# Row maxima of an mLSTM mixer: copied to all partitions by DMA in place of one-hot products

## The chip, the cores and the metric

The kernel runs on one core of a Trainium2 chip. The metric is the device time of one execution in microseconds, as the median of several runs. A core has a matrix engine (PE, TensorE), three engines for elementwise work (DVE, ACT, POOL) and sixteen DMA engines that are fed here mostly by the queue of the synchronisation engine (SP). SBUF is the on-chip memory of 128 partitions, PSUM the accumulators of PE (eight banks, `pb[0]` to `pb[7]`).

## The reference

The program is a two-layer encoder on 256 tokens of width 1024. Layer A is an mLSTM mixer and a mixture of experts (16 experts, 2 per token); layer B is a sliding-window attention and another mixture of experts. The change lies in the mixer of layer A. Per head (there are 4) it computes

```python
b = jnp.cumsum(logf, axis=-1)
d = jnp.where(tri, b[..., :, None] - b[..., None, :] + logi[..., None, :], -jnp.inf)
m_t = jnp.maximum(b + m[..., None], d.max(-1))
s = jnp.einsum('bhjd,bhsd->bhjs', q, k) * jnp.exp(d - m_t[..., None])
num = jnp.einsum('bhjs,bhsv->bhjv', s, v) + ...
den = s.sum(-1) + ...
h = num / jnp.maximum(jnp.abs(den), jnp.exp(-m_t))[..., None]
```

The kernel takes the 256 tokens of a head as one chunk. With a running maximum M over the tokens, the weight of key s for query j is exp(min(0, a_s - M_j)), where a_s is one number for each key and M_j one number for each query. Scores are laid out with keys on partitions and queries along the free axis, so a_s is a column (one number for each partition) and -M_j a row that every partition needs: the "row maxima" of the title.

## The kernel before

All weights pass once through a ring of 22 buffers in SBUF (`ring`, 1 MiB each: 128 partitions of 8 KB). Unit i goes to buffer i modulo 22. SP issues the loads in the order of use, and before it issues unit i (22 or more) it waits until the semaphore `freed` says that PE is done with unit i-22 (`free_slot`, L229). SP works in order: while it waits, nothing behind is issued. Units 0 to 3 hold the q and k weights, 4 to 7 v, 8 to 11 the output gate (U_O), 12 to 15 the output projection, 16 to 23 the gate-and-up weights of the first two experts, 24 and 25 the down weights of the first (L250), 26 to 29 the gate-and-up weights of the third, and so on.

PE's order in this mixer is written out by hand. It projects q and k (L496, into `pb[0]` to `pb[3]`, copied by ACT to `qkT` at L953), the eight gates (L503), and v (`project`, L444: 4 banks, copied by ACT at L964 to `val`). Meanwhile ACT and DVE make the gate rows in `lane`, which are 4 partitions (one for each head) of 256 numbers in `bufC`: `lane[4]` is -M (L1294), `lane[3]` is a. The last of them, L1295, signals `lanes_ready`.

Then PE waits for `lanes_ready` and for the four copies of v (`v_sb`), and runs the small turns (L515): four transposes that bring `lane[3]` and `lane[5]` to columns in `pb[4]`. After these come the one-hot products (L521): for each head a product of a one-hot column of `ident`, repeated over 128 columns, with `lane[4]`, which puts row -M of that head on all 128 partitions of a half of `pb[5]` or `pb[6]` and counts `m_bcast`. Then come the scores of the four heads (L527, L528, into `pb[0]` to `pb[3]`, `s_done`), and the first two of four output-gate projections (L530, L532).

DVE copies the small columns (L1297, L1298), waits for `m_bcast` and makes the exponents with two instructions for each head (L1304, L1305: row from PSUM plus column, minimum with 0, into `wts`, counted in `w_arg`). ACT takes the exponential (L969), POOL multiplies the diagonal blocks by a triangle (L369), DVE multiplies by the scores (L1310, `p_ready`). When `p_ready` is 4 and ACT has emptied `pb[7]` (`o_sb`, L973), PE computes the denominators (L541) and numerators (L547), then the third output-gate projection, the turns of the result (L394) and the output projection. The mixture of experts follows (L625 gate and up, L652 down).

Of the kernel before, what the change touches and what calls it, by code (L numbers as in the profile page):

```python
# [11 lines left out]
SEQ, D = 256, 1024  # L12
P = 128
# [3 lines left out]
M_HEADS, M_V = 4, 256  # L17
# [21 lines left out]
RING = 22  # L39
# [13 lines left out]
def build(nc, x, w_in_a, b_gates_a, mh_norm_a, w_out_a, w_kv_shared, w_q_b, sinks_b, w_out_b,  # L53
          w_router, b_router, w_gu, w_down, ln_g, ln_b, rope, out):
    ctx = ExitStack()
    with ctx:
        def sb(name, shape, dt=F32):
            return ctx.enter_context(nc.sbuf_tensor(name, shape, dt))

        def sem(name):  # L60
            return ctx.enter_context(nc.semaphore(name))


        ring = [sb(f"ring{n}", [P, 2, D]) for n in range(RING)]
        ident = sb("ident", [P, P])
# [10 lines left out]
        h = sb("h", [P, NT, D])  # L76
# [16 lines left out]
        qkT = bufA[:, :].rearrange("p (g n) -> p g n", g=8)  # L93
        gate_o = bufA[:, :].rearrange("p (t n) -> p t n", t=NT)
        val = bufB[:, :].rearrange("p (t n) -> p t n", t=NT)
        wts = bufC[:, :].rearrange("p (h n) -> p h n", h=M_HEADS)
        lane = [bufC[0:M_HEADS, n * SEQ:(n + 1) * SEQ] for n in range(6)]
        tanh_rows = bufC[0:GW, 0:SEQ]

# [56 lines left out]
        pb = [ctx.enter_context(nc.psum_tensor(f"pb{n}", [P, HALF], F32)) for n in range(8)]  # L156
# [13 lines left out]
        qk_sb = sem("qk_sb")  # L170
        gates_done, gates_read = sem("gates_done"), sem("gates_read")
        v_done, v_sb = sem("v_done"), sem("v_sb")
        lanes_ready = sem("lanes_ready")
        small_T, small_sb = sem("small_T"), sem("small_sb")
        m_bcast, s_done = sem("m_bcast"), sem("s_done")
        w_arg, w_exp, w_masked, p_ready = sem("w_arg"), sem("w_exp"), sem("w_masked"), sem("p_ready")
# [51 lines left out]
        def _(sp):  # L228
            def free_slot(i):  # L229

                if i >= RING:
                    sp.wait_ge(freed, i - RING + 1)
                if i == U_KV + RING:
                    sp.wait_ge(qT_done, 4)

            def load(i0, src):

                v = src.rearrange("(q p j) n -> p q j n", p=P, j=2)
                for q in range(src.shape[0] // 256):
                    buf, got = slot(i0 + q)  # L240
                    free_slot(i0 + q)
                    sp.dma_start(buf[:, :, :], v[:, q]).then_inc(got, 16)

            def load_down(i0, src):

                v = src.rearrange("(p q j) n -> p q j n", q=2, j=2)
                for q in range(2):
                    buf, got = slot(i0 + q)
                    free_slot(i0 + q)
                    sp.dma_start(buf[:, :, :], v[:, q]).then_inc(got, 16)  # L250

            def load_by_head(i0, src):

                v = src.rearrange("(k p) n -> p k n", p=P)
                for q in range(4):
                    buf, got = slot(i0 + q)
                    free_slot(i0 + q)
                    sp.dma_start(buf[:, :, :], v[:, 2 * q:2 * q + 2, :]).then_inc(got, 16)
# [120 lines left out]
        def _(pe):  # L379
            mm = nc.tensor.matmul  # L380
# [55 lines left out]
            def project(i0, t, c, bank, done, between={}, frees=False):  # L436


                for k in range(KC):
                    if k in between:  # L440
                        between[k]()
                    if t == 0 and c == 0 and k % 2 == 0:
                        need(i0 + k // 2)
                    last = mm(pb[bank][:, :], hT[:, k, t * P:(t + 1) * P],  # L444
                              slot(i0 + k // 2)[0][:, k % 2, c * HALF:(c + 1) * HALF], start=k == 0, stop=k == KC - 1)
                    if frees and k == 0:
                        last.then_inc(freed, 1)
                    if t == 1 and c == 1 and k in (1, 3, 5):
                        last.then_inc(freed, 1)
                last.then_inc(done, 1)  # L450
# [54 lines left out]
            for t, c, bank in ((0, 0, 5), (0, 1, 6), (1, 0, 7), (1, 1, 4)):  # L505
                if bank == 4:
                    pe.wait_ge(gates_read, 1)
                project(U_V, t, c, bank, v_done)

            pe.wait_ge(lanes_ready, 1)  # L510
            pe.wait_ge(v_sb, 4)
            for n, ln_no in enumerate((3, 5)):
# [4 lines left out]
                    if c == 0:  # L517
                        last.then_inc(freed, 1)
            last.then_inc(small_T, 1)
            for hd in range(M_HEADS):  # L520
                mm(pb[5 + hd // 2][:, (hd % 2) * SEQ:(hd % 2 + 1) * SEQ],  # L521
                   ident[0:M_HEADS, hd:hd + 1].to_broadcast([M_HEADS, P]), lane[4], start=True, stop=True
                   ).then_inc(m_bcast, 1)

            pe.wait_ge(qk_sb, 8)
            for hd in range(M_HEADS):
                mm(pb[hd][:, 0:SEQ], qkT[:, 4 + hd, 0:P], qkT[:, hd, :], start=True, stop=True)  # L527
                mm(pb[hd][:, SEQ:SEQ + P], qkT[:, 4 + hd, P:SEQ], qkT[:, hd, P:SEQ], start=True, stop=True  # L528
                   ).then_inc(s_done, 1)
            project(U_O, 0, 0, 7, o_done)  # L530
            pe.wait_ge(small_sb, 1)
            project(U_O, 0, 1, 4, o_done)  # L532
# [602 lines left out]
        def _(dve):  # L1135
# [162 lines left out]
            V.tensor_scalar(st[:, 8:16], pb[4][:, 8:16], 88.0, None, ALU.min).then_inc(d2a, 1)  # L1298
            dve.wait_ge(d2a, 2)
            dve.sem_inc(small_sb, 1)  # L1300
            dve.wait_ge(m_bcast, M_HEADS)
            for hd in range(M_HEADS):
                mb = pb[5 + hd // 2][:, (hd % 2) * SEQ:(hd % 2 + 1) * SEQ]
                V.tensor_scalar(wts[:, hd, 0:SEQ], mb, st[:, hd:hd + 1], 0.0, ALU.add, ALU.min).then_inc(w_arg, 1)  # L1304
                V.tensor_scalar(wts[:, hd, SEQ:SEQ + P], mb[:, P:SEQ], st[:, 4 + hd:5 + hd], 0.0, ALU.add, ALU.min  # L1305
                                ).then_inc(w_arg, 1)
# [314 lines left out]
            def take_out(n):  # L1621

                t, _, jj = SC_ORDER[n]
                dve.wait_ge(pv_done, (n + 1) // 2)
                V.tensor_copy(hT[:, 4 * jj:4 * jj + 4, t * P:(t + 1) * P],  # L1625
                              pb[SCB[t][0][jj]][:, :].rearrange("p (j n) -> p j n", j=4)).then_inc(outT_sb, 1)
# [46 lines left out]
```

## Time and profile before

| | |
|---|---|
| median of 3 runs | 685.37 us (684.06 to 685.81) |
| the profiled execution | 682.24 us, of it 680.5 us span from the first to the last instruction |
| mean granted TensorE clock | 0.993 of full speed |
| PE busy | 649.2 us, 95% of the span |
| DVE, ACT, POOL busy | 289.8, 147.1, 22.6 us |
| DMA | 231.43 MB, 340 GB/s over the span |

The profile is of one execution. Times in it are us from the first instruction. A matmul's busy time overlaps that of the next one, so a stretch of PE is read from the start of one group to the start of the next.

### The profile page before, as it was taken

Reading aid. Unit: us, or ns where it says so; the run is one execution under the profiler, and the core shown is the slowest. Engines: PE = TensorE matmul, PEld = TensorE weight load, DVE = VectorE, ACT = ScalarE, POOL = GpSimd, SP = SyncE. Lnnn points to the kernel's source line nnn. Section 1 sums busy time; section 2 is a strip of 40 time slices with the busy share of each in tenths; the row PEclk is TensorE's granted clock in tenths of the full one; section 3 lists DMA queues with packets and bytes.
Section 4 is the critical chain, followed back from the end, with each engine's and each line's share of the span. In section 5 each row is a group of like instructions: output and inputs, shape, how many; then the busy total and the mean of one; then the engine's idle time right before and its main releaser. Section 6 shows DMA issues by size and latency. Waiting matters only on the chain.

```text
span 680.5 us, 7169 instructions
## 1 busy us (share of the span) xinstructions
PE 649.2 (95%) x2750; PEld 289.3 (43%) x2750; DVE 289.8 (43%) x768; ACT 147.1 (22%) x331; POOL 22.6 (3%) x41
## 2 busy tenths in 40 slices
PE   5999999999999999999979998999999999999983
PEld 4864564564333333333324454556333333333321
DVE  0001303367435354353545245467453535436356
ACT  1003244131121121211222032333021121021212
POOL 2040100000000000000000011200000000000000
PEclk9999999999999999999999989999999999999998
DMA  8999914254999999999999980915999999999991
GB/s 318 387 403 322 425 73 145 102 184 185 423 422 421 419 421 423 422 417 423 421 417 412 421 344 1 371 40 209 385 422 419 421 421 422 420 421 422 420 394 64
DMA packets 41431, 231.43 MB, mean 340 GB/s; under 512 B 10153, under 2 KB 10153, under 8 KB 15794
## 3 DMA queue, kind: packets, MB, share of 16 engines
q1 hardware_dynamic: 36960, 230.72, 83.1%
q10 hardware_dynamic: 4434, 0.21, 0.4%
q8 instruction: 24, 0.39, 0.2%
q14 instruction: 13, 0.11, 0.0%
HBM read 229.87 MB, written 1.05 MB: 339 GB/s over the span
## 4 chain that ended last, share of the span: by engine, by line
PE 84%; DMA 9%; DVE 3%; ACT 1%; SPq 1%; issue 1%; POOL 0%; POOLq 0%; DVEq 0%; ACTq 0%
PE pb L625 28%; PE pb L444 19%; PE pb L652 14%; DMA ring<-in_w_down 8%; PE pb L496 4%; PE pb L672 3%; PE pb L794 2%; PE pb L602 2%; PE pb L394 1%; PE pb L401 1%; PE pb L581 1%; PE pb L604 1%; DMA h<-in_x 1%; PE pb L412 1%; PE pb L834 1%; PE pb L547 1%
## 5 line engine op out<-in xcount | busy, mean ns | idle before, releaser
L444 PE MATMUL pb<-ring,hT 128*128 128x512 f32 x320 | 144.0, 601 | 0.8 <-DVE hT L1625 0.8
L652 PE MATMUL pb<-ring,bufC 128*64 128x512 f32 x512 | 117.0, 597 | 4.9 <-DVE bufA L1437 2.7
L625 PE MATMUL pb<-ring,hT 128*64 128x512 f32 x512 | 114.0, 593 | 1.0 <-DMA ring<-in_w_gu 1.0
L625 PE MATMUL pb<-ring,bufB 128*64 128x512 f32 x512 | 113.2, 593 | 0.0
L1411 DVE STREAM_TRANSPOSE bufC<-bufC 32x128 f32<-32x128 f32 x256 | 103.0, 403 | 3.8
L1437 DVE COPY bufA<-pb 32x512 f32<-32x512 f32 x64 | 43.7, 682 | 122.9 <-PE pb L652 121.9
L444 PEld LDWEIGHTS pb<-ring,hT 128*128 128x128 f32 x320 | 59.6, 192 | 68.8 <-issue 66.9
L625 PEld LDWEIGHTS pb<-ring,hT 128*64 128x64 f32 x512 | 36.1, 137 | 73.3 <-issue 69.2
L625 PEld LDWEIGHTS pb<-ring,bufB 128*64 128x64 f32 x512 | 36.2, 137 | 71.8 <-issue 70.0
L652 PEld LDWEIGHTS pb<-ring,bufC 128*64 128x64 f32 x512 | 35.0, 136 | 72.8 <-issue 68.1
L1020 ACT ACTIVATE bufA<-pb 32x512 f32<-32x512 f32 x64 | 37.8, 590 | 115.9 <-PE pb L652 115.1
L1025 ACT ACTIVATE bufC<-pb 128x256 f32<-128x256 f32 x32 | 12.3, 384 | 190.7 <-PE pb L625 190.7
L1420 DVE TENSOR_TENSOR bufC<-bufC,pb 128x256 f32<-128x256 f32 x32 | 13.5, 421 | 81.5 <-ACT bufC L1025 81.5
L672 PE MATMUL pb<-bufA,v_shift 128*128 128x512 f32 x64 | 29.5, 604 | 1.7 <-DVE bufA L1437 1.7
L496 PE MATMUL pb<-hT,ring 128*128 128x256 f32 x128 | 29.8, 398 | 0.0
L496 PEld LDWEIGHTS pb<-hT,ring 128*128 128x128 f32 x128 | 25.7, 202 | 3.9
L672 PEld LDWEIGHTS pb<-bufA,v_shift 128*128 128x128 f32 x64 | 11.5, 189 | 19.8 <-issue 19.8
L375 POOL TENSOR_TENSOR bufA<-bufA,st 128x512 f32<-128x512 f32 x8 | 8.1, 1039 | 351.7 <-DVE st L1614 351.7
L394 PE MATMUL pb<-ident,h 128*128 128x128 f32 x64 | 11.4, 321 | 7.4 <-DMA h<-in_x 7.4
L602 PEld LDWEIGHTS pb<-bufC,h 128*128 128x128 f32 x96 | 12.4, 208 | 9.7 <-issue 9.7
L794 PE MATMUL pb<-ring,hT 128*128 128x512 f32 x32 | 14.2, 595 | 1.1 <-ACT hT L923 1.1
L602 PE MATMUL pb<-bufC,h 128*128 128x128 f32 x96 | 14.7, 296 | 0.0
(239 smaller groups left out, 423.7 us busy)
## 6 DMA issues: line engine op xcount, KB each, us to landing
ring<-in_w_gu SPq DMA_DIRECT2D x128, 1024.0 KB, 23.1
ring<-in_w_down SPq DMA_DIRECT2D x64, 1024.0 KB, 24.8
ring<-in_w_in_a SPq DMA_DIRECT2D x12, 1024.0 KB, 18.0
ring<-in_w_out_a SPq DMA_DIRECT2D x4, 1024.0 KB, 21.1
ring<-in_w_q_b SPq DMA_DIRECT2D x4, 1024.0 KB, 22.6
ring<-in_w_out_b SPq DMA_DIRECT2D x4, 1024.0 KB, 24.1
ring<-in_w_kv_shared SPq DMA_DIRECT2D x2, 1024.0 KB, 29.0
h<-in_x SPq DMA_DIRECT2D x4, 256.0 KB, 5.3
```

What stands on the lines that cost most here:

```text
L394: last = nc.tensor.transpose(pb[bank0 + 2 * t + j][:, kk * P:(kk + 1) * P], rows_of(src, t, k), ident[:, :])
L444: last = mm(pb[bank][:, :], hT[:, k, t * P:(t + 1) * P], slot(i0 + k // 2)[0][:, k % 2, c * HALF:(c + 1) * HALF], start=k == 0, stop=k == ...
L496: last = mm(pb[g // 2][:, (g % 2) * SEQ:(g % 2 + 1) * SEQ], slot(U_QK + k // 2)[0][:, k % 2, g * P:(g + 1) * P], hT[:, k, :], start=k == 0 ...
L602: last = nc.tensor.transpose(to, rows_of(h, t, k), table)
L625: last = mm(pb[0][c * 64:(c + 1) * 64, :].rearrange("p (a n) -> p a n", a=2), xe[m % 2][:, k, g * SLOTS:(g + 1) * SLOTS], slot(u_gu(l, u) ...
L652: last = mm(pb[2][c * 64:(c + 1) * 64, :], heT[u == EXPERTS - 1][:, (2 * hf + j) * 64:(2 * hf + j + 1) * 64], w[:, j, c * HALF:(c + 1) * H ...
L672: ins = mm(pb[4 + 2 * t + c][:, :], back[:, t * P:(t + 1) * P], ye[t][:, c * HALF:(c + 1) * HALF], start=False, stop=m == QUADS - 1, skip_ ...
L794: last = mm(pb[4 + t][:, :], hT[:, k, t * P:(t + 1) * P], kvw[:, k % 4, :], start=k == 0, stop=k == KC - 1)
L1020: A(ye[t][g * BLOCK:(g + 1) * BLOCK, HALF:2 * HALF], pb[2][64 + t * BLOCK:64 + (t + 1) * BLOCK, :], ACT.Copy).then_inc(y_sb[t], 1)
L1411: last = V.transpose(heT[to][q_out:q_out + 32, :].rearrange("p (k s) -> p k s", k=FC)[:, :, t * BLOCK:(t + 1) * BLOCK], act_g[n][q_in:q_in ...
L1420: V.tensor_tensor(act_g[u % 2], act_g[u % 2], pb[0][:, 256:512], ALU.mult).then_inc(he_ready, 1)
L1437: V.tensor_copy(ye[t][g * BLOCK:(g + 1) * BLOCK, 0:HALF], pb[2][t * BLOCK:(t + 1) * BLOCK, :]).then_inc(y_sb[t], 1)
```

## The change

The one-hot products are taken out. In their place SP, when it comes to unit 25 (whose buffer is `ring[3]`, free after the q and k projection), waits for `lanes_ready` and issues four transfers inside SBUF: each reads one partition of `lane[4]` (1 KB) and writes it to all 128 partitions of a quarter of the first half of `ring[3]`. It then waits until DVE has made all exponents (`w_arg` 8), and only then loads unit 25 into that buffer and goes on with its list. DVE reads the rows from `ring[3]` in place of PSUM. The scores move ahead of the small turns and of the wait for `lanes_ready` and `v_sb`.

```diff
+        m_rows = ring[3][:, 0, :].rearrange("p (h n) -> p h n", h=M_HEADS)
...
                 if i == U_KV + RING:
                     sp.wait_ge(qT_done, 4)
+                if i == 3 + RING:
+                    sp.wait_ge(lanes_ready, 1)
+                    for hd in range(M_HEADS):
+                        sp.dma_start(m_rows[:, hd, :], lane[4][hd:hd + 1, :].rearrange("p (o n) -> p o n", o=1).to_broadcast([1, P, SEQ])).then_inc(m_bcast, 16)
+                    sp.wait_ge(w_arg, 2 * M_HEADS)
...
+            pe.wait_ge(qk_sb, 8)
+            for hd in range(M_HEADS):
+                mm(pb[hd][:, 0:SEQ], qkT[:, 4 + hd, 0:P], qkT[:, hd, :], start=True, stop=True)
+                mm(pb[hd][:, SEQ:SEQ + P], qkT[:, 4 + hd, P:SEQ], qkT[:, hd, P:SEQ], start=True, stop=True
+                   ).then_inc(s_done, 1)
             pe.wait_ge(lanes_ready, 1)
             pe.wait_ge(v_sb, 4)
             for n, ln_no in enumerate((3, 5)):
...
             last.then_inc(small_T, 1)
-            for hd in range(M_HEADS):
-                mm(pb[5 + hd // 2][:, (hd % 2) * SEQ:(hd % 2 + 1) * SEQ],
-                   ident[0:M_HEADS, hd:hd + 1].to_broadcast([M_HEADS, P]), lane[4], start=True, stop=True
-                   ).then_inc(m_bcast, 1)
-
-            pe.wait_ge(qk_sb, 8)
-            for hd in range(M_HEADS):
-                mm(pb[hd][:, 0:SEQ], qkT[:, 4 + hd, 0:P], qkT[:, hd, :], start=True, stop=True)
-                mm(pb[hd][:, SEQ:SEQ + P], qkT[:, 4 + hd, P:SEQ], qkT[:, hd, P:SEQ], start=True, stop=True
-                   ).then_inc(s_done, 1)
             project(U_O, 0, 0, 7, o_done)
...
-            dve.wait_ge(m_bcast, M_HEADS)
+            dve.wait_ge(m_bcast, 16 * M_HEADS)
             for hd in range(M_HEADS):
-                mb = pb[5 + hd // 2][:, (hd % 2) * SEQ:(hd % 2 + 1) * SEQ]
+                mb = m_rows[:, hd, :]
```

## Rows read from the trace of the kernel before

**Rows 1.** The page: PE's line; slices of 17 us, DMA share in tenths and GB/s.
```profile
PE 649.2 (95%) x2750; PEld 289.3 (43%) x2750; DVE 289.8 (43%) x768; ACT 147.1 (22%) x331; POOL 22.6 (3%) x41
...
DMA  8999914254999999999999980915999999999991
GB/s 318 387 403 322 425 73 145 102 184 185 423 422 421 419 421 423 422 417 423 421 417 412 421 344 1 371 40 209 385 422 419 421 421 422 420 421 422 420 394 64
```
**Rows 2.** The page: the chain that ended last, by engine.
```profile
PE 84%; DMA 9%; DVE 3%; ACT 1%; SPq 1%; issue 1%; POOL 0%; POOLq 0%; DVEq 0%; ACTq 0%
```
**Rows 3.** Timeline of PE, 44 to 110 us: start, length, line, count, [idle before].
```profile
44.71 27.73 PE L444 MATMUL pb<-ring,hT 128*128 128x512 f32 x64
73.22 0.38 PE L515 MATMUL pb<-ident,bufC 4*128 4x4 f32 x4 [0.78 <-ACT bufB L964]
73.46 1.97 PE L521 MATMUL pb<-bufC,ident 4*128 4x256 f32 x8
75.36 0.70 PE L527 MATMUL pb<-bufA 128*128 128x256 f32 x2
...
78.08 13.90 PE L444 MATMUL pb<-ring,hT 128*128 128x512 f32 x32
91.82 2.73 PE L541 MATMUL pb<-misc,bufC 128*128 128x1 f32 x24
```
**Rows 4.** Timeline of DVE: gate rows, first exponent instruction, last product with scores.
```profile
59.26 0.28 DVE L1294 TENSOR_SCALAR bufC<-bufC 4x256 f32<-4x256 f32 x1
59.47 0.41 DVE L1295 TENSOR_TENSOR bufC<-bufC 4x256 f32<-4x256 f32 x1
...
75.47 0.48 DVE L1304 TENSOR_SCALAR bufC<-pb,st 128x256 f32<-128x256 f32 x1 [1.47 <-PE pb L521]
...
80.31 0.56 DVE L1310 TENSOR_TENSOR bufC<-bufC,pb 128x384 f32<-128x384 f32 x1 [0.27 <-POOL bufC L369]
```
**Rows 5.** Timeline of SP's queue: start, time to issue, line, transfer, count.
```profile
63.26 0.91 SPq L250 DMA_DIRECT2D ring<-in_w_down  x2
67.32 6.45 SPq L242 DMA_DIRECT2D ring<-in_w_gu  x4
110.89 2.04 SPq L250 DMA_DIRECT2D ring<-in_w_down  x2
...
163.39 5.48 SPq L242 DMA_DIRECT2D ring<-in_w_gu  x4
```
**Rows 6.** Timeline of PE near the end of the first mixture of experts.
```profile
341.55 1.94 PE L625 MATMUL pb<-ring,hT 128*64 128x512 f32 x8 [0.56 <-DMA ring<-in_w_gu]
```
**Rows 7.** DMA issues, 63.2 to 63.5 us (unit 24): KB, us from issue to landing.
```profile
ring<-in_w_down SPq DMA_DIRECT2D x1, 1024.0 KB, 13.6
```
**Rows 8.** Windows: busy by engine, granted PE clock, DMA share, GB/s.
```profile
60.00:62.00 2.00, 2.00 (x6) 0.80 (x6) 0.00 (x0) 0.00 (x0) 0.00 (x0) 1.00 0.81 75
70.00:72.00 2.00, 2.00 (x6) 0.76 (x4) 0.00 (x0) 0.00 (x0) 0.00 (x0) 1.00 0.99 418
```
**Rows 9.** Timeline of ACT: four exponentials, then the first sigmoid with its table.
```profile
76.24 2.47 ACT L969 ACTIVATE bufC<-bufC 128x384 f32<-128x384 f32 x4 [1.65 <-DVE bufC L1305]
85.20 1.28 ACT L973 ACT_TABLE_LOAD   x1 [6.48 <-PE pb L444]
86.49 0.60 ACT L973 ACTIVATE bufA<-pb 128x512 f32<-128x512 f32 x1
```
**Rows 10.** Windows: where PE's clock fell, in layer B (columns as in rows 8).
```profile
400.00:405.00 5.00, 5.00 (x25) 2.99 (x23) 4.55 (x17) 3.09 (x18) 0.00 (x0) 0.66 0.93 388
```
**Rows 11.** Timeline of PE in that stretch.
```profile
398.71 2.98 PE L834 MATMUL pb<-bufC,bufB 64*128 64x64 f32 x32 [0.96 <-ACT bufB L1109]
401.63 6.87 PE L444 MATMUL pb<-ring,hT 128*128 128x512 f32 x12
```

## The prediction, made before the changed kernel was run

> **What bounds the kernel now.** I read the page first. PE is busy 95% of the span [rows 1] and holds 84% of the chain that ended last [rows 2], so a stretch of the mixer costs time if PE stands in it. The slices show DMA at about 421 GB/s in the expert stages and mostly idle from 85 to 153 us (slices 6 to 9), where the ring is full [rows 1].
>
> The second view is PE's timeline. V is projected until 44.71 + 27.73 = 72.44; PE then stands 0.78 us for ACT's last copy of v, runs the small turns from 73.22, the one-hot products from 73.46, the scores from 75.36 and the output gates from 78.08. The denominators follow at 91.82 without idle time [rows 3]. So the chain exponent, exponential, mask, product (DVE, ACT, POOL, DVE) is hidden now: it runs from 75.47 to 80.31 + 0.56 = 80.87 [rows 4] under two output-gate projections, and has 91.82 - 80.87 = 11 us to spare.
>
> The third view asks whether a shift of PE here reaches the end. SP's loads follow PE through `freed`: at 110.89 it issues the next load only as PE lets go of output-gate weights, and at 163.39 the loads behind the first expert [rows 5]. From then on DMA is saturated [rows 1] and PE has to wait for it only near the stage's end, 0.56 us at 341.55 [rows 6]. Since the saturated stretch starts when PE frees its first buffers, it shifts with PE, and I carry every shift at 90 us to the end in full.
>
> **The change part by part.**
>
> *Removed from PE:* the one-hot products, 75.36 - 73.46 = 1.90 us. *Moved:* the scores, 78.08 - 75.36 = 2.72 us, now directly behind v, so that ACT's last copy is made under them and the idle 0.78 us go. From 72.44 to the output gates PE now takes 78.08 - 72.44 = 5.64 us [rows 3]; afterwards 2.72 + 0.24 (small turns, 73.46 - 73.22) = 2.96. That is 2.68 us less. The scores need `qkT` and `pb[0]` to `pb[3]`, which were finished before v was. The output gates then start at 75.40 and end 13.74 later (91.82 - 78.08), at 89.14. That is when the denominators could start.
>
> *Added:* four transfers, and with them a term that the trace of before doesn't have. Start: SP reaches unit 25 right behind unit 24, at about 63.7 [rows 5]; `lanes_ready` came at 59.47 + 0.41 = 59.9 [rows 4], so that wait is free. Issue costs about half a microsecond each (0.91 for two) on a queue that next stood until 67.32 anyway [rows 5]. But the rows queue behind the weights already issued. Unit 24, issued at 63.26, landed 13.6 us later, at 76.9 [rows 7]; DMA moves 418 GB/s then [rows 8]. So the rows can't land before 76.9, although they are ready at 60.
>
> Size: 4 x 128 x 1 KB = 524,288 bytes. No row shows a transfer within SBUF, so I bound its time. If all sixteen engines work as on weights, 421 GB/s [rows 1], it takes 1.25 us. If what one partition can give is one sixteenth of this, 26.3 GB/s, it takes 19.9 us. In the loads each of sixteen engines carries a sixteenth of the bytes, to its part of 128 partitions; nothing in the trace moves more than 26.3 GB/s through a sixteenth of the partitions. Here one partition at a time, all within the first four, has to give every byte. And the rate does depend on the shape of a transfer: at 60 to 62 us, with the small column loads under way, the engines are 81% busy and move 75 GB/s [rows 8]. I take the slow end, 19.9 us, and keep the other for the range: the rows land at 96.8.
>
> The Trainium skill (SBUF — State Buffer, "Door 1: The DMA port swizzle") says that DMA reaches SBUF by sixteen ports, that partitions 0 to 3 share one, and gives 27.6 GB/s for a transfer over these four; by that the rows would take 19.0 us and land at 95.9, and the estimate would be 696.4. The same page ("Summary: rules for kernel authors") says to reckon 436 GB/s for SBUF to SBUF; by that 1.2 us, and the first rival's time below. No row here shows either.
>
> *The chain behind it:* before, 5.4 us passed from the first exponent to the last product (75.47 to 80.87) [rows 4]. The exponents now read SBUF. The only such instruction in the rows, L1294, took 0.28 us, against 0.48 from PSUM [rows 4] (though on 4 partitions); only the first pair counts, as ACT and POOL set the pace behind it. I take 0.2 off: 5.2 us. The last product ends at 96.8 + 5.2 = 102.0. ACT has to finish the exponentials (2.47 us) before it loads the sigmoid's table (1.28) for `o_sb` [rows 9]; with 0.6 for the sigmoid that ends at about 96.8 + 0.8 + 2.5 + 1.9 = 102.0 too. PE restarts at 102.0 in place of 91.82: +10.2 us. The 2.68 us gained lie inside the idle time (89.14 to 102) and are worth nothing.
>
> *The clock:* an idle PE may come back slower. In layer B, after 0.96 us of idle time and a run of small products, the granted clock stood at 0.66 on average over 5 us (part of them at 1.2 in place of 2.4 GHz), and twelve matmuls of the kind that takes 13.74 / 32 = 0.43 us lasted 6.87 us in place of 5.2: 1.7 us more [rows 3, 10, 11]. Between 0 and 3.4 (twice that) I take 1.7.
>
> *SP held back:* behind the wait for `w_arg` stand the loads of units 25 to 29, 5 MB or 12.5 us of DMA. They would go out at about 99 and land by 113. Nothing needs them before the first expert, whose loads behind show at 163.39, and the load after them waited until 110.89 for PE, who is itself later [rows 5]; DMA is idle there [rows 1]. Cost: nothing. If that cover were gone, each microsecond of it would count.
>
> Sum: +10.2 + 1.7 = +11.9 us. Against the profiled execution: 682.24 + 11.9 = 694.1 (span 680.5 to 692.4). The median of the runs, 685.37, lies 3.1 above that execution; the same difference gives 697.3.
>
> **The rivals.**
>
> *The copy spreads over all engines* (faster). The engines all share in the 512 packets, and if reading one partition is no limit the rows land at 76.9 + 1.25 = 78.1, or at 80.7 if they go at a third of that rate. The chain then ends at 83.3 to 85.9, ahead of 89.14. The gain of 2.68 stays whole: 682.7. For it speaks that DMA is used evenly in every load; against it that every load touches all partitions. It holds up to a landing at 89.14 - 5.2 = 83.9, 7.0 us for the rows, or 75 GB/s.
>
> *Two or three sixteenths* (about the same). At 53 to 75 GB/s the rows land at 83.9 to 86.8 and PE waits up to 2.9 us, which eats what was gained: 683 to 686. Break-even is at 91.82 - 5.2 = 86.6, or 54 GB/s, that is twice the share that I assume.
>
> *The single row is slower still*, for instance half a share, 13 GB/s: 39.9 us, PE restarts 20 us later than forecast, 717. Only if the four rows don't keep even one share busy.
>
> *The change doesn't do what it says*, because SP comes to unit 25 late: if the queue were blocked, the rows would land a few us later in each case. SP's 0.91 us for two loads at 63.26 [rows 5] speaks against it; it is in the range.
>
> **How the numbers follow.** One sixteenth: 0.58. All engines: 0.27. Two or three sixteenths: 0.10. Slower still: 0.05. The likeliest gives 697.3; its own range is 693.5 (no loss of clock, 695.6, and 2 us of spread between runs) to 704 (the row at three quarters of a share, 26.6 us in place of 19.9). To leave out no more than 2 in 10, the range has to reach the first rival: 682.0 to 704. About 0.3% (2.1 us) is what a measurement of this kernel can tell from no change. The rival's 2.68 us is just beyond that, so I put three quarters of its 0.27 on faster: with a little of the middle case 0.22; same 0.13; slower 0.65.
>
> **What would show it.** Right: on SP four issues at about 64 us; DVE's wait ahead of L1304 ended by a DMA at about 97; PE idle from 89 to 102 ahead of L541, with a lower granted clock behind it; the loads of 25 to 29 at about 99 with DMA idle before. The output gates start at 75.4 in any case. Wrong: rows that land within 7 us of unit 24, no idle time ahead of L541, and L541 at 89.1. Wrong in another way: PE late in the expert stages, waiting for units 25 to 29.

## The result and the profile after

The changed kernel takes 693.49 us (median of 4, 692.54 to 694.45) against 685.39 for the kernel before: a ratio of 1.0131, 95% interval 1.0112 to 1.0150, or 8.1 us slower. The profiled execution took 692.54 us, of it 690.6 us span; the mean granted clock is 0.984 (0.993 before). Line numbers of the kernel after differ a little: `project` is L450, the scores L518 and L519, the small turns L526, the denominators L542, the numerators L548, the four transfers L239.

PE first, with the start of each group, its length and the idle time before it.

```profile
43.16 27.73 PE L450 MATMUL pb<-ring,hT 128*128 128x512 f32 x64
70.73 0.59 PE L518 MATMUL pb<-bufA 128*128 128x256 f32 x2
...
73.44 0.41 PE L526 MATMUL pb<-ident,bufC 4*128 4x4 f32 x4
73.78 14.00 PE L450 MATMUL pb<-ring,hT 128*128 128x512 f32 x32
97.41 5.25 PE L542 MATMUL pb<-misc,bufC 128*128 128x1 f32 x24 [9.63 <-DVE bufC L1311]
102.53 8.18 PE L548 MATMUL pb<-bufB,bufC 128*128 128x256 f32 x24
110.54 0.60 PE L460 MATMUL pb<-rows,row_pick 73*128 73x512 bf16 x2
```

Against [rows 3]: from the start of v to the output gates there are now 73.78 - 43.16 = 30.62 us in place of 78.08 - 44.71 = 33.37, a gain of 2.75. Then PE stands for 9.63 us ahead of the denominators, where it didn't stand before; and denominators and numerators last from 97.41 to 110.54, 13.13 us, where they took 7.86 (91.82 to 99.68; the numerators before and the group behind them):

```profile
94.42 5.43 PE L547 MATMUL pb<-bufB,bufC 128*128 128x256 f32 x24
99.68 0.60 PE L454 MATMUL pb<-rows,row_pick 73*128 73x512 bf16 x2
```

What PE waited for shows on SP's queue and on DVE. In the SP rows the second column is the time to issue.

```profile
64.19 0.48 SPq L256 DMA_DIRECT2D ring<-in_w_down  x1
64.78 2.53 SPq L239 DMA_DIRECT2D ring<-bufC  x4
94.24 0.34 SPq L256 DMA_DIRECT2D ring<-in_w_down  x1
94.62 2.29 SPq L248 DMA_DIRECT2D ring<-in_w_gu  x4
121.75 2.04 SPq L256 DMA_DIRECT2D ring<-in_w_down  x2
```
```profile
74.08 0.17 DVE L1299 TENSOR_SCALAR st<-pb 128x8 f32<-128x8 f32 x1
91.89 0.35 DVE L1305 TENSOR_SCALAR bufC<-ring,st 128x256 f32<-128x256 f32 x1 [17.64 <-DMA ring<-bufC]
...
96.71 0.56 DVE L1311 TENSOR_TENSOR bufC<-bufC,pb 128x384 f32<-128x384 f32 x1 [0.27 <-POOL bufC L375]
```

The rows are issued from 64.78 and have all landed at 91.87. DVE could have started at 74.3 and waits 17.64 us for them. The windows of the same stretch (busy time of PE, PEld, DVE, ACT and POOL, granted clock, DMA share, GB/s) say why:

```profile
72.00:74.00 2.00, 2.00 (x15) 1.76 (x15) 0.12 (x1) 0.83 (x1) 0.00 (x0) 1.00 1.03 434
...
77.00:92.00 15.00, 10.78 (x26) 4.45 (x24) 0.11 (x1) 0.00 (x0) 0.00 (x0) 0.97 0.70 26
92.00:108.00 16.00, 10.59 (x37) 9.54 (x38) 6.37 (x20) 5.46 (x11) 3.53 (x8) 0.50 0.80 321
```

From 77 to 92 us the DMA engines are 70% busy and move 26 GB/s; at 72 to 74 us, on weights, it was 434. From 92 to 108 PE has half its clock, 1.2 in place of 2.4 GHz, which it fell to while it stood; that stretch covers the denominators and most of the numerators. The loads of units 25 to 29 run from 94 to 108 and are done when SP is let on at 121.75: holding them back cost nothing.

On the page, the chain that ended last names the new link. It runs back from the denominators through the transfers (`ring<-bufC`, 4%) into what SP had issued ahead of them: DMA has 12% (9% before, [rows 2]) and SP's queue 10% (1%), PE 71% (84%).

```profile
PE 71%; DMA 12%; SPq 10%; DVE 4%; ACT 1%; POOL 1%; issue 1%; POOLq 0%; DVEq 0%; ACTq 0%
PE pb L626 28%; PE pb L653 14%; PE pb L450 12%; DMA ring<-in_w_down 8%; SPq L248 5%; DMA ring<-bufC 4%; SPq L302 3%; PE pb L673 3%; PE pb L795 2%; PE pb L603 2%; PE pb L407 1%; PE pb L400 1%; PE pb L548 1%; PE pb L582 1%; PE pb L605 1%; PE pb L418 1%
```

### The profile page after: what moved, and what is told of

Same layout as the page of the kernel before. It is cut to its first block, busy times and chain, and to the rows that moved or that the text cites. A ratio compares the mean times of both kernels' runs of the same rounds, so it can differ in the third digit from the quotient of the medians.

```text
span 690.6 us, 7158 instructions
## 1 busy us (share of the span) xinstructions
PE 650.1 (94%) x2742; PEld 290.6 (42%) x2742; DVE 289.7 (42%) x768; ACT 146.7 (21%) x331; POOL 22.8 (3%) x41
## 4 chain that ended last, share of the span: by engine, by line
PE 71%; DMA 12%; SPq 10%; DVE 4%; ACT 1%; POOL 1%; issue 1%; POOLq 0%; DVEq 0%; ACTq 0%
PE pb L626 28%; PE pb L653 14%; PE pb L450 12%; DMA ring<-in_w_down 8%; SPq L248 5%; DMA ring<-bufC 4%; SPq L302 3%; PE pb L673 3%; PE pb L795 2%; PE pb L603 2%; PE pb L407 1%; PE pb L400 1%; PE pb L548 1%; PE pb L582 1%; PE pb L605 1%; PE pb L418 1%
## 5 line engine op out<-in xcount | busy, mean ns | idle before, releaser
L450 PE MATMUL pb<-ring,hT 128*128 128x512 f32 x320 | 142.7, 596 | 0.8 <-DVE hT L1626 0.8
L450 PEld LDWEIGHTS pb<-ring,hT 128*128 128x128 f32 x320 | 59.0, 190 | 67.9 <-issue 65.8
L400 PE MATMUL pb<-ident,h 128*128 128x128 f32 x64 | 11.1, 321 | 7.5 <-DMA h<-in_x 7.5
```

The lines of the kernel that those rows point to most:

```text
L450: last = mm(pb[bank][:, :], hT[:, k, t * P:(t + 1) * P], slot(i0 + k // 2)[0][:, k % 2, c * HALF:(c + 1) * HALF], start=k == 0, stop=k == ...
```

## The experiments

### Is it the source?

The first theory is that what one partition can give is a small share of DMA's rate. To test it the transfers keep their bytes, their packets and their place, and read elsewhere. Such a kernel leaves the row maxima out, so it tests the time and is no replacement:

```diff
-  sp.dma_start(m_rows[:, hd, :], lane[4][hd:hd + 1, :]....to_broadcast([1, P, SEQ]))
+  sp.dma_start(m_rows[:, hd, :], h[:, 0, hd * SEQ:(hd + 1) * SEQ])
```

> The changed kernel with one edit: each of the four transfers reads a quarter of the residual h from all 128 partitions, 1 KB from each, in place of one partition of lane[4] 128 times. Bytes, packets, place in the queue and waits are the same; the row maxima are left out, so the weights are computed from other numbers. Theory (one source partition gives about 27 GB/s): the rows land within 3 us of unit 24, PE has no idle time ahead of the denominators, time 685.4 - 2.7 = 682.7 us. Rival (512 packets of 1 KB, or the place behind the weights, are what is slow): they land about 15 us after unit 24's bytes as in the changed kernel, 693.5 us.

It took 680.57 us, 0.9936 of before (0.9914 to 0.9958). By DVE's timeline it starts on the rows at 78.84, and by PE's the denominators follow without idle time:

```profile
78.84 0.35 DVE L1305 TENSOR_SCALAR bufC<-ring,st 128x256 f32<-128x256 f32 x1 [2.50 <-DMA ring<-h]
```
```profile
75.86 14.00 PE L450 MATMUL pb<-ring,hT 128*128 128x512 f32 x32
89.70 2.73 PE L542 MATMUL pb<-misc,bufC 128*128 128x1 f32 x24
92.29 5.43 PE L548 MATMUL pb<-bufB,bufC 128*128 128x256 f32 x24
```

So 512 packets of 1 KB behind the weights are not slow; reading all of them from one partition is. The time is 2.1 us below the 682.7 expected; the section on the moved scores comes back to that. Two runs with four source partitions say what counts as "one":

```diff
+  h[0:4, 0, hd * SEQ:(hd + 1) * SEQ]....to_broadcast([4, P // 4, SEQ])      # sources 0, 1, 2, 3
+  h[0:16:4, 0, hd * SEQ:(hd + 1) * SEQ]....to_broadcast([4, P // 4, SEQ])   # sources 0, 4, 8, 12
```

> The changed kernel with each transfer reading four adjacent partitions (0 to 3) of h, each 32 times, in place of one partition of lane[4] 128 times; the row maxima are left out. Theory A (a group of adjacent partitions shares one way out): still about 27 GB/s, the four transfers take about 19 us, time about 693. Theory B (each partition gives 27 GB/s by itself): about 105 GB/s, 5 us, no idle time ahead of the denominators, 680.6.

> As the run with sources 0 to 3, but from partitions 0, 4, 8 and 12; the row maxima are left out. Theory A (what counts is the group of four partitions): four groups give four times the rate, 105 GB/s, the four transfers take about 5 us, 680.6 us. Theory B: the same 5 us. Theory C (how many partitions or which of them doesn't matter, a source that repeats is slow): 19 us, about 693.

They took 693.96 and 680.73 us, one execution each (684.20 for the kernel before on that chip). Windows of the first and of the second kernel (the last two columns are DMA share and GB/s):

```profile
78.00:80.00 2.00, 2.00 (x6) 0.95 (x5) 0.00 (x0) 0.00 (x0) 0.00 (x0) 1.00 0.21 26
```
```profile
78.00:80.00 2.00, 2.00 (x6) 0.81 (x5) 0.00 (x0) 0.00 (x0) 0.00 (x0) 1.00 0.27 96
```

About four of the sixteen engines work in each (shares 0.21 and 0.27). Four adjacent partitions give 26 GB/s together, no more than one partition did; four partitions that lie four apart give 96. Theory A stands and B and C fall: the limit sits at a group that holds at least partitions 0 to 3, at about 26 GB/s. Whether the 96 are the limit of four groups or of four engines, which carry 4 x 26.3 = 105 GB/s on weights, these runs don't tell. That is the Trainium skill's rule (SBUF — State Buffer, "Door 1: The DMA port swizzle": partitions 0 to 3 behind one port, 27.6 GB/s measured there), now seen for reads within SBUF.

### Can the rows be slow and harmless?

If the rate is fixed, the start isn't. The four rows were ready at 58.99 (58.58 + 0.41, L1296 of the kernel after), and SP got to them at 64.78, behind 5 MB of weights. Two kernels start them earlier, with the change otherwise whole:

```diff
+                if i == 20:
+                    sp.wait_ge(freed, 4)
+                    sp.wait_ge(lanes_ready, 1)
+                    ... the four transfers ...
                 if i == 3 + RING:
-                    sp.wait_ge(lanes_ready, 1)
-                    ... the four transfers ...
                     sp.wait_ge(w_arg, 2 * M_HEADS)
```

> The changed kernel with the four transfers issued ahead of unit 20 in place of ahead of unit 25, right after lanes_ready; the wait for w_arg stays ahead of unit 25. Theory (the rows need 19 us from one partition, but start at 60 in place of 74): they land at about 81, the chain ends at 86.5 ahead of the denominators at 89, no idle time, 682.7 us. Rival (the rows block units 20 to 29 in the same queue for 19 us and the loads then come late): DMA is still busy with unit 29 when PE frees the next buffers at 108, or PE waits for weights in the first experts, 685 us or more.

It took 680.31 us, 0.9931 of before (0.9912 to 0.9949): the rows go from 60.32 and DVE starts on them at 81.46. Timelines of DVE and of SP, and one window of this kernel:

```profile
81.46 0.35 DVE L1307 TENSOR_SCALAR bufC<-ring,st 128x256 f32<-128x256 f32 x1 [6.70 <-DMA ring<-bufC]
```
```profile
60.32 7.91 SPq L240 DMA_DIRECT2D ring<-bufC  x4
68.27 11.66 SPq L250 DMA_DIRECT2D ring<-in_w_gu  x4
79.98 4.21 SPq L258 DMA_DIRECT2D ring<-in_w_down  x2
84.23 1.86 SPq L250 DMA_DIRECT2D ring<-in_w_gu  x4
108.88 2.04 SPq L258 DMA_DIRECT2D ring<-in_w_down  x2
```
```profile
76.00:78.00 2.00, 2.00 (x6) 0.93 (x5) 0.00 (x0) 0.00 (x0) 0.00 (x0) 1.00 0.76 27
```

The rows do hold up the queue, as the rival says: the weights behind them wait and the rate is 26 to 28 GB/s from 64 to 78 us. But all ten loads then pass before SP is let on at 108.88, and over the whole run PE waits for weights 3.8 us, against 3.2 in the kernel before. The other kernel issues them from ACT's queue between its second and third copy of v:

```diff
+            act.wait_ge(freed, 4)
             ... the loop over the four copies of v ...
                 A(val[:, n // 2, ...], pb[bank][:, :], ACT.Copy).then_inc(v_sb, 1)
+                if n == 1:
+                    act.wait_ge(lanes_ready, 1)
+                    ... the four transfers, by act.dma_start; taken out of SP's list ...
```

> The changed kernel with the four transfers issued by ACT in its own queue right after lanes_ready, between its second and third copy of v, in place of SP's queue ahead of unit 25; SP only waits for w_arg ahead of unit 25. Theory (the rows need 19 us from one group of partitions wherever they are issued, and share the engines with the weights of units 20 to 24): they start at about 62 and land between 81 and 88, the denominators wait for at most 2 us, 680 to 683 us. Rival (weights in the other queue hold the rows back as they do in SP's): they land at 92 as in the changed kernel, 693.5.

It took 680.69 us, 0.9931 of before (0.9908 to 0.9953); DVE starts on the rows at 82.60. ACT's queue, DVE and one window of this kernel:

```profile
60.15 4.07 ACTq L967 DMA_DIRECT2D ring<-bufC  x4
```
```profile
82.60 0.35 DVE L1307 TENSOR_SCALAR bufC<-ring,st 128x256 f32<-128x256 f32 x1 [7.32 <-DMA ring<-bufC]
```
```profile
66.00:68.00 2.00, 2.00 (x6) 0.87 (x5) 0.00 (x0) 0.00 (x0) 0.00 (x0) 1.00 0.92 329
```

The rows take 82.60 - 60.15 = 22.45 us from the first issue, about as long as in SP's queue (81.46 - 60.32 = 21.1), but here weights go on beside them: DMA moves 329 GB/s from 66 to 68 us. The rival falls. Both kernels are faster than before, and both keep the slow source.

### What are the moved scores worth by themselves?

Only the order on PE is changed in the kernel before:

```diff
+            ... the scores of the four heads ...
             pe.wait_ge(lanes_ready, 1)
             pe.wait_ge(v_sb, 4)
             ... the small turns, the one-hot products ...
-            ... the scores of the four heads ...
```

> The kernel before with the scores moved ahead of the small turns and nothing else; one-hot products stay on PE and the rows stay in PSUM. Theory: the scores cover ACT's last copy of v, so the 0.78 us of idle time go, and the 1.90 us of the one-hot products stay: output gates start about 4.9 us after v ends (5.64 before), 684.6 us. Rival: the stall is not ACT's copy but something that moves with the small turns; then 685.4 us.

It took 681.67 us, 0.9951 (0.9929 to 0.9974). In its profile v starts at 44.23 and the output gates at 76.68: 32.45 us, 0.92 less than before, near the 0.78 that I expected.

```profile
44.23 27.73 PE L444 MATMUL pb<-ring,hT 128*128 128x512 f32 x64
...
76.68 14.00 PE L444 MATMUL pb<-ring,hT 128*128 128x512 f32 x32
```

Two things follow. First, the larger part of what the two early kernels gain comes with the scores alone. What the transfers add is that the one-hot products leave PE: by the profiles another 32.45 - 30.62 = 1.83 us, by the medians 681.67 - 680.31 = 1.4 us, which the spread of the runs (679.36 to 683.19 and 679.27 to 681.10) doesn't tell from nothing. Second, the median fell by 3.8, four times as much as the profile shows, and both theory and rival (684.6 and 685.4) missed it. So the kernel before loses time in its median that its first profile doesn't show. Four more profiles of it:

> The kernel before, unchanged, for a second profile: the first profiled execution was 3.1 us faster than the median of the runs. Theory (the granted clock falls in some executions at the denominators, after a short idle time and small products, and costs 1.7 us each time): this profile shows a stretch below full clock that the first doesn't, near 75 to 100 us or in layer B, with matmuls there twice as long. Rival: the clock is as in the first profile and the difference lies in the first 45 us, in the waits for x and the first products.

> The kernel before again, for its clock: two profiles so far, 682.24 and 681.47 us, show one stretch or none below full clock, and the median of the timed runs is 684.2 to 685.4. Theory: a profile of about 684 shows one or two more stretches of about 3.4 us at half clock, at the numerators (where the runs with the scores moved showed one) or in layer B. Rival: timed runs are slower for another reason, and profiles stay at 681.5 to 682.5.

> As the run before this one, one more execution of the kernel before.

> As the run before this one, one more execution of the kernel before.

The five executions took 682.24, 681.47, 685.02, 685.80 and 684.22 us. The first shows a fallen clock only in layer B [rows 10], the second nowhere until the end. The third falls twice in this stage; here its PE's timeline and two windows:

```profile
73.25 1.97 PE L521 MATMUL pb<-bufC,ident 4*128 4x256 f32 x8
75.15 0.70 PE L527 MATMUL pb<-bufA 128*128 128x256 f32 x2
...
78.40 1.06 PE L527 MATMUL pb<-bufA 128*128 128x256 f32 x2
79.25 0.45 PE L528 MATMUL pb<-bufA 128*128 128x128 f32 x2
79.55 13.90 PE L444 MATMUL pb<-ring,hT 128*128 128x512 f32 x32
```
```profile
75.00:80.00 5.00, 5.00 (x20) 4.02 (x19) 4.26 (x11) 2.09 (x4) 3.35 (x8) 0.66 1.01 424
...
95.00:100.00 5.00, 5.00 (x21) 4.23 (x21) 0.70 (x4) 1.13 (x4) 0.00 (x0) 0.66 0.00 0
```

Behind the idle 0.78 us, the small turns and the one-hot products, which have 4 rows, the clock falls among the scores: they take 79.55 - 75.15 = 4.40 us in place of 2.72, 1.68 more. It does so in two of the five profiles of the kernel before, and in none of the nine of kernels with the scores ahead. The clock falls at the numerators in three of the five (7.0 to 8.5 us in place of 5.4), and in several of the others too. The rival, a difference in the first 45 us, doesn't hold: v starts between 43.95 and 44.92 in all five, and latest in the fastest.

Two of five against none of nine could still be chance. The clocks of the timed runs say the same, though: 0.991 on average in the eleven runs of the kernel before, 0.994 in the six with the scores moved. What is missing to 1, times the span, is 6.1 and 4.2 us. That makes about 2 us (an estimate, since a low clock costs nothing where PE waits), and with the 0.92 about 2.9 of the 3.8 us, inside the interval (1.8 to 4.9). By these numbers a part of the gain is the clock; that all the rest is, isn't shown, nor what makes it fall in one execution and not in the next.

### What does the idle time cost?

```diff
             project(U_O, 0, 1, 4, o_done)
+            stay_awake(5, 18)
             pe.wait_ge(o_sb, 1)
             pe.wait_ge(p_ready, M_HEADS)
```

> The changed kernel with 18 products of the identity into the unused bank pb[5] (7.7 us of PE work) put in front of the denominators, where PE is idle for 9.6 us. Theory (the granted clock costs the difference): the clock stays at full speed, denominators and numerators take 7.9 us as before the change in place of 13.1, time 693.5 - 5.2 = 688.3 us. Rival (the weights that land at the same time, or late numerators, slow that stretch): it keeps 13.1 us and the time stays at 693.5.

The filling was too long: each product shows as two records of 0.43 us, so the 18 took 15.5 us and held PE until 102.95, 5.5 us after the rows would have let it go. The time is 695.15 us. But the stretch behind tells what was asked:

```profile
87.43 15.68 PE L407 MATMUL pb<-ident 128*128 128x512 f32 x36
102.95 2.73 PE L543 MATMUL pb<-misc,bufC 128*128 128x1 f32 x24
105.55 5.43 PE L549 MATMUL pb<-bufB,bufC 128*128 128x256 f32 x24
110.81 0.60 PE L460 MATMUL pb<-rows,row_pick 73*128 73x512 bf16 x2
```

Denominators and numerators take 7.86 us as before the change, against 13.13: the clock accounts for 5.27 us. The rival, weights that land at the same time, falls: from 102 to 108 us DMA moves 422 to 430 GB/s beside these products, and they run at full clock. With 10 products:

> The changed kernel with 10 products of the identity into pb[5] ahead of the denominators; the 18 of the run before took 15.7 us and kept PE past the landing of the rows, 10 take 20 x 0.43 = 8.7 us of the 9.6 us of idle time. Theory (the clock costs 5.2 us of the loss): denominators and numerators take about 7.9 us in place of 13.1, time 693.5 - 5.2 = 688.3 us. Rival (loads that run at the same time cost it): 693.5 us.

It took 690.03 us, 1.0082 of before (1.0052 to 1.0113): 3.5 us of the 8.1 come back, not 5.2. In its profile PE goes into the denominators at 97.41 at full clock (2.81 us), but the numerators take 7.11; the clock stands at 0.66 from 100 to 105. Together they take 9.62 us (97.41 to 107.03), 3.51 less than 13.13, which is what the time gave back. So the filling removes the fall of the idle time and leaves one at the numerators, such as the kernel before has in three profiles of five.

The price of the idle time isn't the same each time: in the run with sources 0 to 3 PE stands 9.97 us, and denominators and numerators then take 11.99 us (99.30 to 111.29), 4.13 more than 7.86.

## Why the prediction was right, and where it wasn't

The direction and the mechanism held, and so did the size: 697.3 was forecast, 693.49 measured, inside the range from 682.0 to 704.0 and at the lower edge of the likeliest case's own range (693.5). That the sum came so close is partly luck. Two terms of the sum were off in opposite directions, and the step from the profiled execution to the median was a third miss.

*The gain on PE.* 2.68 us forecast, 2.75 measured, and, as forecast, it lay inside the idle time.

*The transfer.* One sixteenth of DMA's rate, 26.3 GB/s, was right: 26 to 28 GB/s. The landing was not: 96.8 forecast, 91.9 measured. The step that failed is the start. I put it where unit 24 has landed. It landed at 77.3 in this profile too (64.19 + 13.1), but 524,288 bytes at 27 GB/s take 19.4 us and end at 91.9, so at that rate they began at about 72.5, nearly 5 us before that. The windows show the change-over: DMA falls from 459 to 70 GB/s between 74 and 75.5 us and stays busy, about 2 us ahead of unit 24's landing. So the first engines turn to the rows while others still carry weights; which engine does what, the views don't show.

```profile
73.50:74.00 0.50, 0.50 (x6) 0.48 (x6) 0.12 (x1) 0.00 (x0) 0.00 (x0) 1.00 1.08 459
...
75.00:75.50 0.50, 0.50 (x2) 0.19 (x1) 0.00 (x0) 0.00 (x0) 0.00 (x0) 1.00 0.78 70
```
```profile
ring<-in_w_down SPq DMA_DIRECT2D x1, 1024.0 KB, 13.1
ring<-bufC SPq DMA_DIRECT2D x4, 128.0 KB, 20.7
```

*The chain behind the rows.* 5.2 us forecast; 91.89 to 96.71 + 0.56 = 97.27 is 5.4. The exponents do read SBUF faster (0.35 against 0.48 [rows 4]); POOL and ACT set the pace all the same.

*The clock.* 1.7 us forecast, 5.27 measured. I took the price from a stretch of large matmuls that lost a third of 5 us [rows 10, 11]. Here the fall lasts from 91 to 108 us: it begins in the idle time and doesn't end under the products of one column. The bound of 3.4 was too low as well, also against the 4.13 of the run with sources 0 to 3.

The numerators end at 110.54 in place of 99.68, 10.9 us later, where the sum had 11.9. PE restarted at 97.41 and not at 102.0, 4.6 us earlier than forecast, and the clock cost 3.6 more: 11.9 - 4.6 + 3.6 = 10.9. The two misses cancel for the larger part, and nothing in the argument made them do so.

*The way to the end.* That a shift of PE here is carried in full held. At the products of layer B (398.71 before [rows 11], 409.79 after) it is 11.1 us. Of this 1.45 go right behind, because the clock fell there in the first execution of the kernel before and not in this one (5.42 us for the twelve matmuls that took 6.87 [rows 11]); the spans differ by 10.1.

*From the execution to the median.* The profiled executions differ by 692.54 - 682.24 = 10.3 us, the medians by 8.1. The first profile of before was one of its quicker executions, without a fallen clock in this stage; the three profiles near its median have one or two there, and a lower mean clock (0.988 to 0.990 against 0.993). I carried the difference over as if both kernels had the same distance to their medians.

*The rivals.* The spread over all engines gave 682.7, and needed less than 7 us for the rows; it is what happens with 128 sources (680.6, and the 2.1 us below it are of the kind that the moved scores show by themselves). The point of decision held as well: the four-group source moves 96 GB/s, above the 75 that were asked, and PE waits 0.45 us. That SP held back costs nothing held in every kernel. Both figures that the prediction takes from the Trainium skill (SBUF — State Buffer) can now be judged: the 27.6 GB/s agree with the rows' 26 to 28; the 436 GB/s that the same page ("Summary: rules for kernel authors") gives for SBUF to SBUF don't hold for a source in one group.

## What to carry to other kernels

A row copied by DMA to all partitions costs its bytes times 128, read through the share of the partitions that hold it: 512 KB took 21 to 22 us from issue to use, in SP's queue and in ACT's, with no weights ahead in the same queue. Either read from partitions that lie in different groups (the runs that did so left the row maxima out, so no complete kernel of that kind was timed), or start it so early that it may be slow: ahead of five weight loads in place of behind them, the same change went from 1.3% slower to 0.7% faster. Time a change's parts apart, too: of those 0.7%, 0.5 came with the moved scores alone. And before a price is taken from one profile, look whether the clock of that execution is the usual one.

## What the runs showed of the hardware

- Reading within SBUF: one partition, or four adjacent ones, 26 to 28 GB/s; four partitions that lie four apart, 96 GB/s. The transfer from one partition shows the sixteen engines 70 to 80% busy and holds up what is behind it in its queue (26 to 28 GB/s from 64 to 78 us); issued in ACT's queue it lets weights pass (329 GB/s from 66 to 68 us).
- Without any change of code, the granted clock falls in some executions, to 0.50 to 0.68 on average over 5 us with PE busy throughout, behind products of 4 rows or of one column; the one among the scores cost 1.7 us. In the slowest of the five executions of the kernel before (685.80 us) denominators and numerators took 11.22 us in place of 7.86, so 3.4 us more; the fastest (681.47 us) has no fall there.
- After 9.6 us of idle time the clock stayed at 1.2 GHz for almost another 11 us under products of one column and of 256, at a price of 5.3 us; after 9.97 us in another kernel the price was 4.1.
